# Hybrid decoder step: inner LayerNorms from rows of statistics, the next layer's second slot begun behind the first, and filler matmuls in TensorE's waits

### Which function is being tuned?

```python
def layer_norm(x, g, b):
    xf = x.astype(jnp.float32)
    mu = jnp.mean(xf, -1, keepdims=True)
    var = jnp.mean(jnp.square(xf - mu), -1, keepdims=True)
    return ((xf - mu) * lax.rsqrt(var + EPS) * g.astype(jnp.float32) + b.astype(jnp.float32)).astype(x.dtype)
...
    for i in range(DEPTH):
        j = i // N_MIXERS
        kind = i % N_MIXERS
...
            fp, c1, h1 = rglru_mixer(xp, zc, zh, *w)
...
        xp = layer_norm(DN_ALPHA * xp + fp, ln_g[i], ln_b[i])
        xs = layer_norm(DN_ALPHA * xs + fs, ln_g[i], ln_b[i])
```

### Which lines change?

- Inner norms: the sums of x and of its squares are multiplied by a full 128x128 matrix of 1/1024, so the mean and the mean square come as rows on all partitions, in two column parts. ScalarE squares the mean, VectorE subtracts, ScalarE takes Ln and then Exp with scale -0.5, which gives 1/sd as a row. The one-column matmuls, the column statistics, the reciprocal and the turn back by TensorE are gone. The means are subtracted in six pieces instead of four.
- ScalarE writes `xh` of a tile first; the write of `xT` with the bias is moved behind (from tile 3 on, three tiles later) and left out in the first norm, and VectorE adds the bias itself where it makes `xl`.
- The next layer's second slot: its 288 high columns are multiplied two tiles behind the first slot's tiles (`next_high`), and only its low columns follow (`multiply_low`).
- `keep_busy`: 16 matmuls of 512 columns by weight tiles into a bank that nobody reads, in TensorE's waits of each inner norm.
- A few waits on `ln_kept`, and an activation-table preload at the head of `out_scalar` for inner layers.

The list of semaphore names is left out of the diff.

```diff
...
@@ -214,9 +214,50 @@

+NEXT_BEHIND = 2
+
+
 def multiply_new_x(pe, k, s, use, layer):

-    multiply_as_made(pe, k, s, use, k.xh, k.xl, "x_tile", [(KT * (layer - 1) + i + 1, (i,)) for i in range(KT)])
+    def products(par, out, i, cols):
+        for n, (w, m) in enumerate(((k.wh, k.xh), (k.wh, k.xl), (k.wl, k.xh))):
+            mm = pe.matmul(out, w[par][:, i, :], m[:, i, cols], start=i == 0 and n == 0, stop=i == KT - 1 and n == 2)
+        return mm
+
+    def next_high(i):
+        if i == 0:
+            pe.wait_ge(k.sem["w_lo"], s + 3)
+            pe.wait_ge(k.sem["p_evac1"], use // 2)
+        products(1, k.proj[:, 1, 0:T - HALF], i, slice(HALF, T))
+
+    pe.wait_ge(k.sem["w_lo"], s + 2)
+    pe.wait_ge(k.sem["p_evac0"], use // 2)
+    pe.wait_ge(k.sem["s_evac"], use)
+    for i in range(KT):
+        pe.wait_ge(k.sem["x_tile"], KT * (layer - 1) + i + 1)
+        products(0, k.proj[:, 0, 0:T - HALF], i, slice(HALF, T))
+        mm = products(0, k.proj_lo[:, 0:HALF], i, slice(0, HALF))
+        if i == KT - 1:
+            mm.then_inc(k.sem["pe_slot"], 1)
+        if i >= NEXT_BEHIND:
+            next_high(i - NEXT_BEHIND)
+    for i in range(KT - NEXT_BEHIND, KT):
+        next_high(i)
+
+
+def multiply_low(pe, k, par, use):
+
+    pe.wait_ge(k.sem["s_evac"], use)
+    for i in range(KT):
+        for n, (w, m) in enumerate(((k.wh, k.xh), (k.wh, k.xl), (k.wl, k.xh))):
+            mm = pe.matmul(k.proj_lo[:, 0:HALF], w[par][:, i, :], m[:, i, 0:HALF], start=i == 0 and n == 0, stop=i == KT - 1 and n == 2)
+    mm.then_inc(k.sem["pe_slot"], 1)
+
+
+def keep_busy(pe, k, par, count):
+
+    for _ in range(count):
+        pe.matmul(k.proj[:, 1, :], k.wh[par][:, 0, :], k.wh[par][:, 0:4, :].rearrange("p a n -> p (a n)"), start=True, stop=True)

@@ -414,7 +455,10 @@
                           (lambda mm: gates(i - 1)) if i else None)
-        multiply_slot(pe, k, s0 + 2 * i + 1, 1, u0 + 2 * i + 1, u0 // 2 + i, 1, k.xh, k.xl)
+        if i == 0 and j:
+            multiply_low(pe, k, 1, u0 + 1)
+        else:
+            multiply_slot(pe, k, s0 + 2 * i + 1, 1, u0 + 2 * i + 1, u0 // 2 + i, 1, k.xh, k.xl)
     gates(KT - 1)
@@ -1148,7 +1192,7 @@
             multiply_new_x(pe, k, s0, u0, 1)
-        elif p.slot is not None:
+        elif p.slot is not None and p.slot > 1:
             slot_half(p.slot, True)
@@ -1762,6 +1806,7 @@
         pe.wait_ge(sem["c_params"], 64)
+        pe.wait_ge(sem["ln_kept"], x_kept(2))
         for c in range(QB):
@@ -1967,7 +2012,8 @@
             else:
-                slot_part(at, True, n % 2, n % 2, at, x)
+                if at > 1:
+                    slot_part(at, True, n % 2, n % 2, at, x)
                 if units:
@@ -2433,6 +2479,7 @@

+    dve.wait_ge(sem["ln_kept"], x_kept(2))
     for m in range(KT):
@@ -2468,6 +2515,20 @@

+LN_PARTS = (slice(HALF, T), slice(0, HALF))
+
+
+def mean_row(k, part):
+
+    return k.r[:, part, 0:LN_PARTS[part].stop - LN_PARTS[part].start]
+
+
+def square_row(k, part):
+
+    bank = k.proj_lo if part else k.x
+    return bank[:, 0:LN_PARTS[part].stop - LN_PARTS[part].start]
+
+
 def row_of(bank):
@@ -2540,6 +2601,21 @@
     sums = k.xsum, k.sqsum[layer]
+    if not last:
+        for part, cols in enumerate(LN_PARTS):
+            pe.wait_ge(sem["ln_sum"], each + KT - 1 + part)
+            pe.wait_ge(sem["ln_sqs"], each + KT - 1 + part)
+            pe.matmul(mean_row(k, part), k.ones_d[:], sums[0][:, cols], start=True, stop=True)
+            pe.matmul(square_row(k, part), k.ones_d[:], sums[1][:, cols], start=True, stop=True).then_inc(sem["ln_half"], 1)
+        pe.wait_ge(sem["w_hi"], {0: SLOT_B, 1: SLOT_C, 2: SLOT_A[1]}[layer] + 1)
+        keep_busy(pe, k, 0, 4)
+        pe.wait_ge(sem["ln_vrow"], 2 * layer + 2)
+        keep_busy(pe, k, 0, 3)
+        pe.wait_ge(sem["ln_irow"], 2 * layer + 2)
+        keep_busy(pe, k, 0, 5)
+        pe.wait_ge(sem["ln_x"], each + 1)
+        keep_busy(pe, k, 0, 4)
+        return

@@ -2547,32 +2623,18 @@
                 mm = pe.matmul(k.x[:, at:at + 1], t[:, c * P:(c + 1) * P], k.ones_d[:, 0:1], start=True, stop=True)
-            elif not last:
-                mm = pe.matmul(k.x[:, at:at + 1], t[:, T - P:T], k.ones_d[:, 0:1], start=True, stop=True)
             else:
                 for q in range(4):
                     mm = pe.matmul(k.x[NS * q:NS * q + NS, at:at + 1], t[:, SEQ:T], k.ones_d[:, 0:1], start=True, stop=True)
         return mm

-    for part, chunks, cols in ((1, (2, 3, 4), slice(HALF, SEQ)), (2, (0, 1), slice(0, HALF))):
+    for part, chunks in ((1, (2, 3, 4)), (2, (0, 1))):
         pe.wait_ge(sem["ln_sum"], each + KT - 2 + part)
         pe.wait_ge(sem["ln_sqs"], each + KT - 2 + part)
         for c in chunks:
             mm = by_token(c)
-        if not last:
-            mm = pe.matmul(k.r[:, 0, cols], k.ones_d[:], k.xsum[:, cols], start=True, stop=True)
-            if part == 1:
-                mm = pe.matmul(k.r[:, 1, 0:NS], k.ones_d[:], k.xsum[:, SEQ:T], start=True, stop=True)
     mm.then_inc(sem["ln_mean"], 1)
-    if last:
-        turn_tile(pe, k, KT - 1, range(CH))
-        return
-    pe.wait_ge(sem["ln_inv"], layer + 1)
-    for c in range(QB):
-        pe.matmul(k.s[:, 0, c * P:(c + 1) * P], k.lns[:, 15 + c:16 + c].broadcast_to([P, P]), k.ident[:], start=True, stop=True)
-    at = P - NS
-    pe.matmul(k.s[:, 1, 0:NS], k.lns[at:P, 15 + QB:16 + QB].broadcast_to([NS, P]), k.ident[at:P, at:P],
-              start=True, stop=True).then_inc(sem["ln_rows"], 1)
+    turn_tile(pe, k, KT - 1, range(CH))

@@ -2601,6 +2663,8 @@
     last = layer == k.last
+    if not last:
+        act.preload_act_table_set("natural_log_exp_and_others")
     for n in range(ahead, KT + 1):
@@ -2615,22 +2679,58 @@

+X_KEPT = ((), tuple(range(KT)), tuple(range(KT)))
+
+
+def x_kept(layer):
+
+    return sum(len(tiles) for tiles in X_KEPT[:layer])
+
+
 def ln_scalar(act, k, layer):
     sem = k.sem
-    for part, cols in enumerate((slice(HALF, T), slice(0, HALF))):
-        square_last(act, k, layer, part, cols)
-    act.wait_ge(sem["ln_var"], layer + 1)
-    act.activation(k.lns[:, 10:15], k.lns[:, 5:10], ACT.Sqrt, bias=k.eps[:]).then_inc(sem["ln_sd"], 1)
     if layer == k.last:
+        for part, cols in enumerate(LN_PARTS):
+            square_last(act, k, layer, part, cols)
+        act.wait_ge(sem["ln_var"], 1)
+        act.activation(k.lns[:, 10:15], k.lns[:, 5:10], ACT.Sqrt, bias=k.eps[:]).then_inc(sem["ln_sd"], 1)
         copy_turned(act, k, KT - 1)
         return
+
+    def squared_mean(part, cols):
+        act.wait_ge(sem["ln_half"], 2 * layer + part + 1)
+        act.activation(k.sq[0][:, 0, cols], mean_row(k, part), ACT.Square).then_inc(sem["ln_msq"], 1)
+
+    def inverse(part, cols):
+        act.wait_ge(sem["ln_vrow"], 2 * layer + part + 1)
+        chain_log = act.activation(k.sq[0][:, 1, cols], k.sq[0][:, 1, cols], ACT.Ln, bias=k.eps[:])
+        chain_log.then_inc(sem["ln_log"], 1)
+        act.wait_ge(sem["ln_log"], 2 * layer + part + 1)
+        act.activation(row_of(k.s)[:, cols], k.sq[0][:, 1, cols], ACT.Exp, scale=-0.5).then_inc(sem["ln_irow"], 1)
+
+    square_last(act, k, layer, 0, LN_PARTS[0])
+    square_last(act, k, layer, 1, LN_PARTS[1])
+    for part, cols in enumerate(LN_PARTS):
+        squared_mean(part, cols)
+        inverse(part, cols)
     s = (SLOT_B, SLOT_C, SLOT_A[1])[layer] + 1
-    split_high(act, k, s, s // 2, 1)
+
+    def kept(i):
+        if i in X_KEPT[layer]:
+            act.wait_ge(sem["x_tile"], KT * layer + i + 1)
+            act.activation(k.xT[:, i, :], k.xT[:, i, :], ACT.Identity,
+                           bias=k.par_m[:, i, 4 + layer:5 + layer]).then_inc(sem["ln_kept"], 1)
+
     for i in range(KT):
         act.wait_ge(sem["ln_norm"], KT * layer + i + 1)
-        bias = k.par_m[:, i, 4 + layer:5 + layer]
-        act.activation(k.xh[:, i, :], k.xT[:, i, :], ACT.Identity, bias=bias)
-        act.activation(k.xT[:, i, :], k.xT[:, i, :], ACT.Identity, bias=bias).then_inc(sem["ln_x"], 1)
+        act.activation(k.xh[:, i, :], k.xT[:, i, :], ACT.Identity,
+                       bias=k.par_m[:, i, 4 + layer:5 + layer]).then_inc(sem["ln_x"], 1)
+        if i == 1:
+            split_high(act, k, s, s // 2, 1)
+        if i > 2:
+            kept(i - 3)
+    for i in range(KT - 3, KT):
+        kept(i)

@@ -2707,6 +2807,8 @@

+    if layer == k.last:
+        dve.wait_ge(k.sem["ln_kept"], x_kept(layer))
     for m in range(KT):
@@ -2729,21 +2831,31 @@
     mean, square = k.x[:, 0:CH], k.x[:, CH:2 * CH]
-
-    def less_mean(j):
-
-        x = k.xT[:, 2 * j:2 * j + 2, :]
-        dve.tensor_tensor(x, x, row_of(k.r).unsqueeze(1).broadcast_to([P, 2, T]), ALU.subtract).then_inc(sem["ln_z"], 1)
+    high_cols, low_cols = LN_PARTS
+    pieces = ((0, 4, high_cols), (0, 2, low_cols), (2, 2, low_cols), (4, 4, high_cols), (4, 2, low_cols), (6, 2, low_cols))
+    needed = (2, 2, 3, 3, 5, 5, 6, 6)
+
+    def variance(part, cols):
```

(70 more changed lines are left out.)

### Where does the old version spend its time?

One profiled execution on the slowest core, in us unless ns is written; L12 is line 12 of the kernel. 1 busy time (PEld: TensorE's weight loads), 2 busy tenths in 40 slices (PEclk: granted clock), 3 DMA queues, 4 the chain that ended last, 5 costly groups with the idle time before them and its releaser, 6 DMA issues.

```text
span 1571.7 us, 33403 instructions
## 1 busy us (share of the span) xinstructions
PE 1434.7 (91%) x12546; PEld 1306.7 (83%) x12546; DVE 974.7 (62%) x2099; ACT 723.0 (46%) x1403; POOL 608.3 (39%) x728
## 2 busy tenths in 40 slices
PE   5999889999999998888799999999999799799985
PEld 4998779888888875778789989888988599799885
DVE  4467572446555665545658778867977743646755
ACT  1577333335444444422535455454544532467721
POOL 1466343222222220146325435434445545256531
PEclk6999979999999998999799999999999799899987
DMA  3322233567667666632122414324333242222221
GB/s 119 85 74 72 65 89 109 176 196 222 214 205 226 207 193 218 196 95 76 45 73 65 114 45 125 108 69 114 108 84 95 62 116 84 81 73 79 79 58 58
DMA packets 282537, 179.72 MB, mean 114 GB/s; under 512 B 18906, under 2 KB 280826, under 8 KB 282376
## 3 DMA queue, kind: packets, MB, share of 16 engines
q1 hardware_dynamic: 282376, 177.58, 38.3%
HBM read 160.67 MB, written 16.86 MB: 113 GB/s over the span
## 4 chain that ended last, share of the span: by engine, by line
PE 57%; DVE 21%; ACT 7%; issue 6%; SPq 3%; POOL 3%; DMA 2%; DVEq 0%; ACTq 0%; POOLq 0%
PE proj L197 7%; PE proj L1755 7%; PE proj_lo L1755 7%; PE proj_lo L197 6%; PE proj L986 5%; PE proj_lo L986 4%; DVE conv L2257 3%; PE r L997 3%; PE x L1081 2%; POOL w_low L172 2%; PE s L1042 2%; DVE m L2286 1%; SPq L890 1%; PE s L1009 1%; DVE m L2302 1%
## 5 line engine op out<-in xcount | busy, mean ns | idle before, releaser
L172 POOL TENSOR_TENSOR w_low<-w_raw,w_high 128x256 fp32r<-128x256 f32 x608 | 526.2, 896 | 854.4 <-ACT w_high L163 854.4
L163 ACT ACTIVATE w_high<-w_raw 128x1024 fp32r<-128x1024 f32 x152 | 160.5, 1056 | 142.8 <-PE proj_lo L1755 51.2
L1755 PE MATMUL proj<-xh,w_high 128*128 128x288 f32 x440 | 136.3, 310 | 4.4 <-POOL w_low L172 3.0
L1755 PE MATMUL proj<-xh,w_low 128*128 128x288 f32 x440 | 131.1, 298 | 0.0
L1755 PE MATMUL proj<-xl,w_high 128*128 128x288 f32 x440 | 130.9, 298 | 0.0
L1755 PE MATMUL proj_lo<-xh,w_high 128*128 128x256 f32 x440 | 128.9, 293 | 0.0
L1755 PE MATMUL proj_lo<-xl,w_high 128*128 128x256 f32 x440 | 125.7, 286 | 0.0
L1755 PE MATMUL proj_lo<-xh,w_low 128*128 128x256 f32 x440 | 124.7, 283 | 0.0
L1755 PEld LDWEIGHTS proj_lo<-xh,w_high 128*128 128x128 f32 x440 | 84.8, 193 | 10.0 <-issue 10.0
L1755 PEld LDWEIGHTS proj<-xh,w_high 128*128 128x128 f32 x440 | 84.7, 192 | 8.5 <-POOL w_low L172 5.0
L1755 PEld LDWEIGHTS proj_lo<-xl,w_high 128*128 128x128 f32 x440 | 84.8, 193 | 0.0
(11 more groups left out here) (477 smaller groups left out, 4338.4 us busy)
## 6 DMA issues: line engine op xcount, KB each, us to landing
k_pages<-in_cache_k SPq DMA_DIRECT2D x256, 128.0 KB, 2.6
v_pages<-in_cache_v SPq DMA_DIRECT2D x256, 128.0 KB, 2.4
w_raw<-in_c_in_w SPq DMA_DIRECT2D x48, 512.0 KB, 3.9
w_raw<-in_a_in_w SPq DMA_DIRECT2D x32, 512.0 KB, 3.9
w_raw<-in_b_in_w SPq DMA_DIRECT2D x32, 512.0 KB, 4.2
w_raw<-in_a_out_w SPq DMA_DIRECT2D x16, 512.0 KB, 3.9
st<-in_state_ssd_h SPq DMA_DIRECT2D x16, 512.0 KB, 4.7
out_ssd_h_sample<-st SPq DMA_DIRECT2D x16, 512.0 KB, 6.4
```

What stands on the lines that cost most here:

```text
L163: act.activation(k.wh[par][:], k.raw[par][:], ACT.Copy).then_inc(k.sem["w_hi"], 1)
L172: step = pool.tensor_tensor(k.wl[par][:, tiles, :], k.raw[par][:, tiles, :], k.wh[par][:, tiles, :], ALU.subtract)
L1755: mm = pe.matmul(out, w[par][:, i, :], x[:, i, cols], start=first and opens and i == 0 and n == 0, stop=last and i == KT - 1 and n == 2, s ...
```

### What were the times without the change?

| | |
|---|---|
| median of 3 runs | 1575.88 us (1572.28 to 1580.37) |
| profiled execution | 1573.39 us, span 1571.7 us |
| TensorE matmul busy | 1434.7 us (91%), 12,546 matmuls |
| VectorE busy | 974.7 us (62%) |
| ScalarE busy | 723.0 us (46%) |
| GpSimd busy | 608.3 us (39%) |
| mean granted TensorE clock | 0.940 |
| chain that ended last | TensorE 57%, VectorE 21%, ScalarE 7%, issue 6% |

### Did it help?

The edit hardly moved the run time (-0.49%).

The changed kernel takes 1569.01 us (median of 11 runs, 1566.63 to 1572.26) against 1577.89 us for the kernel before (11 runs, 1572.28 to 1580.37). The ratio is 0.9951, with a 95% interval of 0.9940 to 0.9961: faster by 7.7 us by the ratio and by 8.9 us by the medians. The forecast was a gain of 15 us.

The account below looks back on a forecast made before the run. Around each inner norm the chain that ended last was taken to leave TensorE and run over VectorE and ScalarE. Savings of 3 x 4.2 + 2 + 0.5 = 15 us gave 1561 us, range 1552 to 1570.

Parts of the forecast that it names:

- This step: Statistics of the inner norms: last sums to first scaling in the third norm falls from 7.3 to about 3.4 us, 4 us saved.
- The step that failed: Around the three inner norms: whatever is saved on the chain over VectorE and ScalarE moves the rest of the kernel forward.
- the sum: Whole kernel: 3 x 4.2 + 2 + 0.5 = 15 us saved, so 1561 us.
- The tiles: VectorE's tiles, some 14 us in all: the 0.60 us wait on ScalarE goes, the bias costs slightly more; 0 to 0.5 us saved.
- The second slot: Its 24 high products, 3.19 us, move into gaps: about 2 us in the SSD layer, about 0.5 in attention, a weight wait in RG-LRU.
- The third norm: Norm ahead of the RG-LRU layer: 4.2 us saved, with the second slot's gain turning into a wait for the third slot's weights.
- The unread matmuls: Filler matmuls at the inner norms: fall into waits and keep the clock up for the first tiles, which have slack; counted 0.
- The strongest counter-case: At the norms: fillers, delayed xT writes and GpSimd's weight splits collide, holding the tiles back 6 us a norm; about 1579 us.

### Why the prediction named the right direction and twice the size

The forecast was 15 us less, 4.7, 6.2 and 4.2 us at the three inner norms; the kernel came out 7.7 us faster by the ratio (0.9951, 0.9940 to 0.9961). Below, a slot is a block of 128 output features, and a saving is followed by when ScalarE begins to round the weights of a given slot. The savings at single norms compare one profiled execution of each kernel.

**What made the kernel faster.** Where the unread matmuls were taken out and the second slot was put back behind the first, the kernel still took 1570.0 us, 6.0 us below the kernel before in the same comparison (ratio 0.9967, 0.9947 to 0.9986). The new statistics and tile order therefore make most of the gain; the intervals of the two ratios overlap, so the share of the rest isn't settled by them. Rows of statistics replace one-column matmuls, five-column arithmetic, a reciprocal and a turn back through TensorE: from the last sums on TensorE to the first scaled tile the third norm took 7.34 us before and 2.99 us after. This step, forecast as 7.3 to 3.4 us, was right. The four row operations have no load of an activation table among them; the kernel before had one of 1.28 us for Sqrt beside the statistics of the second and third norm. The Trainium skill, ScalarE: Activation LUTs, section "Table sets: the hidden batching unit", says that one set holds both exp and ln; the trace agrees, since Exp follows Ln without a load. The Trainium skill, ScalarE: Activation LUTs, section "Rules for kernel authors", budgets about 2.7 us for every switch to another set; here the load took 1.28 us, with 1.31 us from the end of the operation ahead of it to the start of the one behind it, and the measurement decides.

**The step that failed: that whatever is saved at a norm moves the rest of the kernel forward.** At the first norm 5.3 us were gained by the attention layer's third slot, and 1.9 us were left at its ninth. SyncE, whose queue issues the loads, had become the limit. It runs a fixed sequence of weight loads, reads of page numbers (5.3 us for a batch of eight) and 24 loads of cache pages (about 14 us), which begins with one weight load and comes to the next group of key pages 53 us later. In the kernel before that sequence set only the ninth slot: with one batch of reads moved to where SyncE stood idle the ninth came 4.9 us earlier and the eighth no earlier than the slots ahead of it; in the change ScalarE waited for the landing of weights at three slots in a row, 3.09, 2.29 and 4.39 us. The change also started the sequence later, at 226.28 us for 224.32 us (0.6 us of this it was behind already), because the second slot's weights are rounded behind two tiles. With one batch moved in both kernels, the first norm's gain was 3.4 us at the third slot and 3.8 us at the ninth: none of it was lost, and the changed kernel took 1561.84 us (ratio 0.9919). The prediction looked at TensorE, VectorE and ScalarE and at no queue.

**A cost that the sum lacked: 1.2 us for a moved table load.** The norm's new Ln and Exp leave another activation table in place than the old Sqrt did. At the head of the attention layer a load of 1.28 us is gone, which is some 1.2 us of the 5.3 us above; the same load then stands ahead of the layer's first Tanh, at 357.75 us, where TensorE waits 1.01 us for what follows it. Six profiled kernels with the new norms all lose 1.2 us around that place, three with the old norms lose none. No run takes the load alone away.

**The tiles: forecast 0 to 0.5 us saved, measured 0.8 us lost.** VectorE works without a wait and needs 15.0 us for the eight tiles, 14.2 us before. The wait of 0.60 us on ScalarE went, as forecast. But subtracting the high part with the bias, which makes `xl`, takes 0.78 us against 0.73, and the second tile's takes 1.23 us, in each of the three norms, while GpSimd makes the second slot's low weights. The scaling that follows it, which reads one operand from PSUM, takes its usual 0.77 us beside the same GpSimd work. The Trainium skill, SBUF — State Buffer, section "Who interferes with whom", says that a VectorE instruction with two SBUF inputs contends with a GpSimd instruction that reads SBUF; the trace agrees, 1.23 against 0.78 us.

**The second slot: forecast 2 us in the SSD layer, kept about 0.2.** This is the term that missed most at the second norm, where 3.9 us were kept for 6.2. With its high columns behind the first slot's tiles it ends 1.8 us earlier counted from the norm's last sums, so the mechanism and its size were right. What was missing is what follows: 64 matmuls of 32 columns in the time steps take 10.19 us, 8.67 us without this part of the change and 8.44 us in the kernel before. The granted clock falls to 0.50 (1.2 GHz) about 3.5 us after they begin, and about 5.2 and 5.4 us after in the other two; what brings it about is open. All nine profiles agree: 9.97 to 10.19 us in the four kernels with this part, 7.93 to 9.12 us in the five without it. In the attention layer 0.5 us was forecast; at the first norm 1.9 us are kept with the part and 1.5 us without it. In the fourth layer the forecast was nothing, because the third slot's low weights come too late, and the trace shows that wait as 1.89 us of TensorE; norm 3 gains 3.2 us with the part and 3.1 us without it.

**The third norm: forecast 4.2 us, measured 3.2.** Of the 4.35 us of the statistics, the tiles take back 0.8, and the row copy that releases the third slot's weights starts 0.3 us after its matmuls, behind ScalarE's delayed writes of xT, where before it started 0.04 us after them.

**The unread matmuls: forecast 0, measured 0 within the spread.** They hold the granted clock at 1.00 (2.4 GHz) where it is 0.52 without them, in a stretch whose pace VectorE sets, and the second and third norm gain 3.8 and 3.2 us without them. The kernel without them took 1568.7 us against 1569.0 us (ratios 0.9962 and 0.9951, intervals overlapping).

**The sum.** 1.88, 3.86 and 3.17 us are kept at the three norms, 8.9 us, and the moved table load takes 1.2 us back: 7.7 us. The ratio gives 7.7 us and the medians 8.9 us, but the two profiled spans lie only 5.5 us apart, so how closely this sum fits is partly luck. The strongest counter-case, tiles held back by 6 us a norm, did occur in kind (late writes of xT, GpSimd beside VectorE) at about a sixth of that size, 0.8 and 0.3 us at the third norm.

**What stays open.** Why the clock falls at different places in nearly equal programs isn't settled. In the kernel before with one batch of reads of page numbers moved, 4.1 us of lead were lost again in the SSD layer, where the clock stood at 0.50 for a further 6.8 us; that kernel ended at a ratio of 1.0000. So the 13.3 us between the two kernels with the earlier batch are more than the change's own steps explain. And both kernels with the second slot put back lose a further 1.4 and 2.1 us between the SSD layer's fifth slot and the third norm, for a reason that no run shows.

### What carries over to other kernels?

Before a saving at a join between layers is counted, ask what the next stage's loads hang on: the queue that issues them has a program of its own length, and a gain on the computing engines ends where that program becomes the limit. An idle wait ahead of it is the place for its bookkeeping. A new activation function changes which table is in place for everything behind it, so the table loads of the whole kernel are to be followed, place by place: here there are 38 before and 38 after, and one of them moved to a place where TensorE waits for it. Moving a small operation behind others (here the rounding of the second slot's weights) can start such a program later. And filler work on an engine can be worth nothing where another engine sets the pace, as here.

### What did the runs show of the hardware?

- Reading eight page numbers from SBUF into SyncE's registers took 5.3 us, about 0.65 us each with the arithmetic between, and held up every load that SyncE issues after them.
- The granted clock fell to 0.57 and 0.50 in two stretches of 3 us in which the profile shows TensorE busy for all 3.00 us, in 64 matmuls of 32 columns.
- A VectorE operation that reads two operands from SBUF took 1.23 us beside GpSimd work and 0.78 us without; one with an operand in PSUM took 0.77 us beside it.
- An activation-table load took 1.28 us on ScalarE. Behind a norm with Ln and Exp, the next Exp needed none and the next Tanh did; with the load ahead of that Exp instead, the Tanh needed none.
